# A decoder layer's front end rebuilt: modulation columns as row sums, context in two halves

## The chip, the cores and the metric

The kernel runs on one Trainium2 chip, on 8 cores at once, each with its own copy of all weights to read. A core has TensorE (matrix products, into PSUM), VectorE, ScalarE and GpSimd, and SyncE, whose queue issues nearly all transfers here. The time is device microseconds of the slowest core. Cores 0 to 3 are one die, 4 to 7 the other.

## What is computed

One layer of a hybrid decoder for 1024 tokens of width 1024. Cut to what matters here:

```
mod = silu(c) @ w_mod + b_mod                 # 6 parts of 1024
sh_m, sc_m, ga_m, sh_f, sc_f, ga_f = split(mod, 6)
h = rmsnorm(x, g_pre_mix) * (1 + sc_m) + sh_m
u = h @ w_in                                  # conv, q, six k/v projections, gates
y_conv = rmsnorm(short_conv(u_conv)); y_attn = rmsnorm(nsa(q, k.., v.., gates))
x = x + ga_m * rmsnorm(concat(y_conv, y_attn) @ w_out, g_post_mix)
h = rmsnorm(x, g_pre_ffn) * (1 + sc_f) + sh_f
x = x + ga_f * rmsnorm((silu(h @ w_gate) * (h @ w_up)) @ w_down, g_post_ffn)
```

The attention has three branches: compressed blocks, selected blocks and a window. All is float32. Products that need it are taken in three parts: each operand is split in a rounded high part and the rest, and hi x hi, hi x lo and lo x hi are summed.

## The kernel before, in words

Every core computes 128 tokens of the result (its own tile, the last of its context) and holds the 1024 tokens up to them as context. The k and v projections run over the whole context on every core, the q and conv projections, the output and the feed-forward part over the own tile only.

**Transfers.** All weights are laid out on the host in blocks of 128 x 2048 (1 MB). STREAM lists them in the order in which SyncE's queue issues them; RAW_AT gives each its place among six buffers in raw (and a few others later), and the queue waits before a block until its place's last block has been used. The queue is in order, so all later blocks wait too. The first blocks are m01 0 and 1 (modulation weights of the shift and scale), then the eight tiles of context x (512 KB each), then a (a k tile's 384 columns of three k/v projections, 192 KB) and m01 in turn, kw and v (the other k/v projections), eight blocks m25, wc1, q, and c (conv projections).

**Modulation.** The first two parts of mod are needed as columns (one value per partition). mod_first adds eight weight blocks of 128 x 512, each scaled by a column of silu(c), into acc; mod_first_sum on TensorE sums acc over partitions by matmuls with a vector of ones; mod_first_vec makes sh1 and a1. One round serves two of the eight k tiles. Parts 3 and 4 (PARTS), for the feed-forward part, are added up by mod_later into macc of 128 x 1024 in the same way, beside the v items, and column_sums sums them on TensorE (16 matmuls each) into sh2 and a2. Parts 2 and 5 are needed as rows and stay as they are.

**First pass.** ScalarE squares each context tile (with the row's sum), GpSimd takes the root, VectorE scales the tile by it. TensorE transposes (x_transpose) one k tile of 512 tokens into one PSUM bank; ScalarE makes hn from it (scale a1, bias sh1), then its rounded copy hhi; VectorE makes the rest, hlo. That is a chunk (k, hf); there are 16, in the order k, then half. first_pass multiplies a chunk by the three column groups of a block, three matmuls each. TensorE's order for chunk i is: first_pass(i, 0), x_transpose(i + 2), first_pass(i, 1), first_pass(i, 2). The a block is split by ScalarE (split_hi) and VectorE (split_lo) into whi and low before its first chunk. hlo is made for each chunk by itself.

**After it.** The kw item in two parts, eight v items, the gate, the compression (wc1), four q items; then ORDER, a list written out by rule, interleaves attention with the conv projections (the c blocks, line 1331). c block 0 goes to the place of m25 block 7, whose second step mod_later(7, 1) stands in VectorE's program behind the gate item.

**GpSimd** builds the distance tables: iotas and padding masks first, then the roots, then a copy of hn's last columns for each k tile (hown), with one table each behind those of k = 1, 2 and 3.

Of the kernel before, what the change touches and what calls it, by code (L numbers as in the profile page):

```python
# [19 lines left out]
P = 128  # L20
# [31 lines left out]
A_COLS = 3 * P  # L52
KW_EL = DT * (P + NG)
CHUNKS = [(c, min(HALF, D_FF - c)) for c in range(0, D_FF, HALF)]
STREAM = [("m01", 0, BLK, "mod"), ("m01", 1, BLK, "mod"), ("a", 0, A_COLS, "split"), ("m01", 2, BLK, "mod"),
          ("m01", 3, BLK, "mod")]
for _k in range(1, DT):
    STREAM.append(("a", _k, A_COLS, "split"))
    if _k + 3 < DT:
        STREAM.append(("m01", _k + 3, BLK, "mod"))  # L60
# [67 lines left out]
M01_STEPS, M25_STEPS = 4, 2  # L128
# [14 lines left out]
VECS = [("c", DT), ("b_sh", DT), ("b_sc", DT), ("g1", DT), ("g2", DT), ("gc", CT), ("ga", CT), ("cw0", CT),  # L143
# [107 lines left out]
def build(nc, dram, out):  # L251
    keep = ExitStack()
    with keep:
# [10 lines left out]
        macc_own = sb("macc_own", [P, D])  # L264
        whi = sb("whi", [P, S, BLK], F32R)
# [4 lines left out]
        b1 = sb("b1", [P, DT])  # L270
        sh1 = sb("sh1", [P, DT])
# [40 lines left out]

        blocks = zone([("raw", [P, R, BLK], F32)], [("low", [P, R, BLK], F32R)])
# [28 lines left out]
        z3 = zone([("padm", [P, SEQ], F32), ("padc", [P, N_CMP], F32), ("acc", [P, 2, HALF], F32)],  # L342
# [33 lines left out]
        x_in = [sem(f"x_in{t}") for t in range(TT)]  # L376
        raw_in = [sem(f"raw_in{s}") for s in range(R_HN + 1)]
# [5 lines left out]
        mod_acc, mod_sum, mod_vec = sem("mod_acc"), sem("mod_sum"), sem("mod_vec")  # L383
# [72 lines left out]
        def _(sp):  # L456
            sp.dma_start(vec[:], dram["vec"]).then_inc(vec_in, 16)
            for n, (kind, i, w, use) in enumerate(STREAM):
# [25 lines left out]
                if n == 1:  # L484
                    for t in range(TT):
                        sp.dma_start(xin[:, t, :], dram["x_ctx"][t]).then_inc(x_in[t], 16)
# [19 lines left out]
        def _(pool):  # L506
# [8 lines left out]
            ch.inc(nc.gpsimd.iota(dist_sel[:], pattern=[[-1, SEQ]], base=OWN0, channel_multiplier=1,  # L515
                                  allow_small_or_imprecise_dtypes=True))
# [8 lines left out]
            ch.inc(nc.gpsimd.iota(nz[:], pattern=[[0, 1]], base=0, channel_multiplier=1,  # L525
                                  allow_small_or_imprecise_dtypes=True))
            pool.wait_ge(vec_in, 16)
# [25 lines left out]
            for t in range(TT):  # L553
                pool.wait_ge(x_sq, t + 1)
                nc.gpsimd.tensor_scalar(ss[:, t:t + 1], ss[:, t:t + 1], EPS, 1.0, ALU.add, ALU.mult).then_inc(x_ms, 1)
                pool.wait_ge(x_ms, t + 1)
                nc.gpsimd.tensor_tensor(rstd[:, t:t + 1], ss[:, t:t + 1], half_neg[:, 0:1], ALU.pow
                                        ).then_inc(x_rstd, 1)


            for k in range(DT):
                pool.wait_ge(hn_done, 2 * k + 2)
                nc.gpsimd.tensor_copy(hown[:, k, :], hn[:, k % 2, SEQ - NCV:SEQ]).then_inc(hown_ok, 1)
                if k == 1:
                    table(dist_win, [[-1, NWIN]], OWN0 - WIN0, padm[:, WIN0:])
                elif k == 2:
                    table(dist_cmp, [[-CMP_STRIDE, N_CMP]], OWN0 - (CMP_STRIDE - 1), padc[:])
                elif k == 3:
# [3 lines left out]
            pool.wait_ge(mod_sum, DT // 2)  # L572
# [5 lines left out]
            def part_start(part):  # L578

                if part >= 2:  # L580
                    pool.wait_ge(macc_sum, part - 1)
                elif part == 0:

                    pool.wait_ge(xt_ps, 2 * DT)
                nc.gpsimd.memset(macc[part][:], 0.0).then_inc(macc_zero, 1)
                pool.wait_ge(macc_zero, part + 1)
                pool.dma_start(macc[part][0:1, :], dram["b25"][part:part + 1, :]).then_inc(brow_in[part % 2], 16)

            part_start(0)
            part_start(1)  # L590
# [58 lines left out]
        def _(act):  # L649
# [8 lines left out]

            act.wait_ge(vec_in, 16)
            nc.scalar.activation(siluc[:], vcol("c"), ACT.Silu).then_inc(silu_c, 1)  # L660

            for t in range(TT):
                act.wait_ge(x_in[t], 16)
                if t >= 2:
                    act.wait_ge(x_sq, t - 1)
                nc.scalar.activation(hn[:, t % 2, :], xin[:, t, :], ACT.Square, scale=D ** -0.5, accum_out=ss[:, t:t + 1]
                                     ).then_inc(x_sq, 1)
            act.wait_ge(x_sq, TT)

            for k in range(DT):  # L670
                split_hi(AT["a", k])
                if k % 2 == 0:
                    act.wait_ge(mod_vec, k // 2 + 1)
                for hf in range(2):
                    i = 2 * k + hf
                    cols = slice(hf * HALF, (hf + 1) * HALF)
                    act.wait_ge(xt_ps, i + 1)
                    if k >= 2:
                        act.wait_ge(h_lo, i - 3)
                        act.wait_ge(hown_ok, k - 1)  # L680
# [916 lines left out]
```

## Time and profile before

| | us |
|---|---|
| three runs | 349.44, 350.47, 360.27 |
| median | 350.47 |
| span of the profiled execution, slowest core (core 0) | 346.4 |
| spans of the eight cores | 336.7 to 346.4 |
| TensorE busy on core 0 | 299.3 (86%) |
| VectorE | 248.9 (72%) |
| ScalarE | 183.6 (53%) |
| GpSimd | 82.2 (24%) |
| moved by the DMA engines | 84.40 MB, mean 244 GB/s |

The span goes from the first to the last instruction of a core; it is one execution, while the runs are others, with what lies around the span. Engines in the rows: PE is TensorE's matmuls, PEld its weight loads, DVE is VectorE, ACT ScalarE, POOL GpSimd, SPq SyncE's queue. The granted clock is that of TensorE, 1.00 being 2.4 GHz and 0.50 being 1.2 GHz. L12 is line 12 of the kernel.

### The profile page before, as it was taken

The page shows a single profiled execution, that of the slowest core. Times are in us where ns is not written, and L with a number is a line of the kernel's source. Part 1 is how long each engine was busy: PE and PEld are TensorE (multiplying, and loading weights), DVE is VectorE, ACT ScalarE, POOL GpSimd, SP SyncE. Part 2 cuts the span into 40 slices and gives each one's busy share as a digit, 9 for nine tenths or more (in the row PEclk, how much of TensorE's full clock was granted, in tenths as well). Part 3 has the DMA queues.
Part 4 walks back from the last instruction along what each step waited for, and adds up shares of the span by engine and source line. Part 5 has one row for each costly group of instructions (what it writes and reads, how often), then busy time and mean ns, then how long its engine had stood idle before and what let it go on. Part 6 is the DMA issues. An engine that isn't in the chain of part 4 may idle for free.

```text
span 346.4 us, 4605 instructions; the slowest of 8 cores (336.7 to 346.4 us)
## 1 busy us (share of the span) xinstructions
PE 299.3 (86%) x1700; PEld 248.0 (72%) x1700; DVE 248.9 (72%) x388; ACT 183.6 (53%) x283; POOL 82.2 (24%) x136
## 2 busy tenths in 40 slices
PE   0258597999999999599999989978999999978993
PEld 0225486888999999589988967435788888956682
DVE  1757878734777726178989987953589988979972
ACT  1376154564952162144457877054877777745730
POOL 8661404005001001089764530120000000000000
PEclk9999789899999899899999999998999999999999
DMA  7998653298199908999998003369999999999501
GB/s 214 306 345 298 213 152 93 95 315 293 45 298 291 344 6 262 305 340 348 343 351 358 5 0 121 121 173 324 318 341 357 345 343 343 355 309 379 236 1 61
DMA packets 14118, 84.40 MB, mean 244 GB/s; under 512 B 1808, under 2 KB 2960, under 8 KB 5008
## 3 DMA queue, kind: packets, MB, share of 16 engines
q1 hardware_dynamic: 13968, 84.10, 72.1%
q8 instruction: 13, 0.21, 0.2%
q14 instruction: 9, 0.07, 0.1%
q0 software_dynamic: 128, 0.02, 0.0%
HBM read 83.58 MB, written 0.52 MB: 243 GB/s over the span
## 4 chain that ended last, share of the span: by engine, by line
PE 63%; DVE 14%; DMA 9%; issue 5%; ACT 5%; SPq 2%; POOL 2%; DVEq 0%; POOLq 0%; ACTq 0%
PE ps L1191 13%; PE ps L1193 13%; PE ps L1192 13%; PE ps L1331 6%; DMA xin<-in_x_ctx 5%; DMA raw<-in_c 4%; PE ps L1310 3%; PE ps L1398 3%; DVE macc_own L913 3%; DVE acc L891 2%; PE ps L1202 2%; PE ps L1360 2%; DVE low L875 1%; PE ps L1440 1%; PE ps L1379 1%
## 5 line engine op out<-in xcount | busy, mean ns | idle before, releaser
L875 DVE TENSOR_TENSOR low<-raw,whi 128x2048 fp32r<-128x2048 f32 (+3 forms) x23 | 36.9, 1604 | 7.1 <-ACT whi L657 7.0
L657 ACT ACTIVATE whi<-raw 128x2048 fp32r<-128x2048 f32 (+3 forms) x23 | 31.5, 1368 | 11.1 <-PE ps L1193 8.9
L1331 PE MATMUL ps<-hown,raw 128*128 128x130 f32 (+1 forms) x224 | 29.0, 286 | 4.0 <-DMA raw<-in_c 4.0
L1331 PEld LDWEIGHTS ps<-hown,raw 128*128 128x128 f32 x224 | 27.6, 199 | 4.7 <-DMA raw<-in_c 4.3
L1191 PE MATMUL ps<-hhi,whi 128*128 128x512 f32 (+1 forms) x64 | 26.7, 416 | 2.3 <-DVE hlo L938 2.3
L633 POOL TENSOR_SCALAR ms_own<-ms_half 128x1 f32<-128x1 f32 x2 | 0.6, 308 | 111.1 <-ACT osum L805 111.1
L778 ACT ACTIVATE pth<-ps 128x512 fp32r<-128x512 f32 (+2 forms) x32 | 17.2, 539 | 18.1 <-PE ps L1398 17.9
L1191 PE MATMUL ps<-whi,h2hi 128*128 128x512 f32 (+1 forms) x64 | 25.8, 403 | 0.0
L1192 PE MATMUL ps<-hlo,whi 128*128 128x512 f32 (+1 forms) x64 | 25.0, 391 | 0.0
L1193 PE MATMUL ps<-hhi,low 128*128 128x512 f32 (+1 forms) x64 | 24.8, 388 | 0.0
L681 ACT ACTIVATE hn<-ps,sh,a 128x512 f32<-128x512 f32 x16 | 12.4, 777 | 22.9 <-PE ps L1202 18.1
L1193 PE MATMUL ps<-whi,h2lo 128*128 128x512 f32 (+1 forms) x64 | 24.3, 379 | 0.0
L891 DVE SCALAR_TENSOR_TENSOR acc<-raw,siluc,acc 128x512 f32<-128x512 f32 x28 | 23.2, 828 | 0.9
L770 ACT ACTIVATE prob<-prob,smin 128x64 f32<-128x64 f32 (+2 forms) x24 | 18.4, 768 | 7.8 <-DVE smin L1056 7.8
L938 DVE TENSOR_TENSOR hlo<-hn,hhi 128x512 fp32r<-128x512 f32 x16 | 12.4, 774 | 13.5 <-ACT hhi L684 13.5
L1076 DVE TENSOR_TENSOR ptl<-ps,pth 128x512 fp32r<-128x512 f32 (+2 forms) x32 | 19.7, 618 | 2.3 <-ACT pth L778 2.0
L602 POOL TENSOR_SCALAR prob<-prob,wgt 128x64 f32<-128x64 f32 (+2 forms) x24 | 18.6, 789 | 9.7 <-DVE wgt L1070 9.7
L875 DVE TENSOR_TENSOR low<-raw,whi_kv 128x2048 fp32r<-128x2048 f32 x8 | 18.3, 2289 | 3.1 <-ACT whi_kv L657 3.1
L1213 PE MATMUL ps<-ones,acc 128*128 128x1 f32 x32 | 5.6, 296 | 17.1 <-DVE acc L891 17.1
L1192 PE MATMUL ps<-low,h2hi 128*128 128x512 f32 (+1 forms) x56 | 20.2, 360 | 0.0
L1191 PE MATMUL ps<-whi,hhi 128*128 128x256 f32 (+2 forms) x72 | 19.9, 276 | 0.0
L1193 PE MATMUL ps<-whi,hlo 128*128 128x256 f32 (+2 forms) x72 | 19.9, 276 | 0.0
(236 smaller groups left out, 854.0 us busy)
## 6 DMA issues: line engine op xcount, KB each, us to landing
raw<-in_m SPq DMA_DIRECT2D x21, 1024.0 KB, 7.1
raw<-in_gu SPq DMA_DIRECT2D x12, 1024.0 KB, 15.9
raw<-in_dn SPq DMA_DIRECT2D x8, 1024.0 KB, 18.4
raw_kv<-in_gu SPq DMA_DIRECT2D x6, 1024.0 KB, 17.5
raw<-in_c SPq DMA_DIRECT2D x5, 1024.0 KB, 18.4
xin<-in_x_ctx SPq DMA_DIRECT2D x8, 512.0 KB, 14.6
raw_cmp<-in_gu SPq DMA_DIRECT2D x4, 1024.0 KB, 11.6
raw<-in_q SPq DMA_DIRECT2D x2, 1024.0 KB, 7.7
```

Of the source, the lines that this page charges most:

```text
L602: r = nc.gpsimd.tensor_scalar(v, v, wgt[:, u % 2, s:s + 1], 1.0, ALU.mult, ALU.mult)
L657: nc.scalar.activation(hi_block(n), raw_block(n), ACT.Copy).then_inc(w_hi, 1)
L681: nc.scalar.activation(hn[:, k % 2, cols], ps[:, B_T, :], ACT.Identity, scale=a1[:, k:k + 1], bias=sh1[:, k:k + 1]).then_inc(hn_done, 1)
L770: nc.scalar.activation(v, v, ACT.Exp, bias=smin[:, u % 2, s:s + 1], scale=-1.0, accum_out=ssumexp[:, u % 2, s:s + 1]).then_inc(e_done, 1)
L778: nc.scalar.activation(pth[0:n_, m % NPB, 0:w], ps[0:n_, B_PT + m % NPT, 0:w], ACT.Copy).then_inc(pt_hi, 1)
L875: nc.vector.tensor_tensor(lo_block(n), raw_block(n), hi_block(n).bitcast(F32), ALU.subtract).then_inc(w_lo, 1)
L891: nc.vector.scalar_tensor_tensor(a, w, siluc[:, r:r + 1], a, ALU.mult, ALU.add).then_inc(mod_acc, 1)
L1076: nc.vector.tensor_tensor(ptl[0:n_, m % NPB, 0:w], ps[0:n_, B_PT + m % NPT, 0:w], pth[0:n_, m % NPB, 0:w].bitcast(F32), ALU.subtract).then ...
L1191: nc.tensor.matmul(dst, shi, mhi, start=start, stop=False)
L1192: nc.tensor.matmul(dst, shi, mlo, start=False, stop=False)
L1193: return nc.tensor.matmul(dst, slo, mhi, start=False, stop=stop)
L1331: r = nc.tensor.matmul(dst, w[:, j % 2, k, :], hown[:, k, NCV - width:NCV], start=(k == 0), stop=(k == DT - 1))
```

## The change

1. **First two parts of mod.** Their weights are laid out transposed: in block m01 k the 128 output columns of k tile k lie on the partitions, 1024 inputs along each, for the shift and the scale. silu(c) is put on all partitions as a row (cbs): a row of c is loaded, spread by two matmuls with ones, and passed through Silu by ScalarE. VectorE's mod_col multiplies 128 x 1024 by cbs and sums along the row straight into the column, with the bias as starting value. mod_first does this twice and makes a1 by one small product, for one k tile. acc, mod_first_sum and mod_first_vec go.
2. **Parts 3 and 4** the same way (mod_second), in the slots that mod_later had; column_sums goes from TensorE and VectorE. mod_later(7, 1) stands ahead of the gate item.
3. **Order of transfers.** vec, a row of c and context tiles 0 to 3 first; then m01 0 to 7, each with its a block behind it; tiles 4, 5 behind block 1 and tiles 6, 7 behind block 2. The a blocks have their own room (araw) and no longer take places in raw; their halves are ahi1 and alow.
4. **Order of the first pass.** FIRST: the first half of k = 0, 1, 2, then the second half of k = 0, 1, 2, then both halves of k = 3 to 7. Tiles 0 to 3 are scaled by VectorE, tiles 4 to 7 by ScalarE (x_late). Transposes alternate between two banks, hn has four slots of 512. For k >= 3 hlo is made once for both halves (h_lo_both).
5. GpSimd takes the roots of tiles 0 to 3 ahead of the iotas, those of 4 to 7 ahead of the masks; tables come behind the copies of k = 2, 3, 4. whi shares its room with ahi1, so kw's split waits for four a blocks to be used and v's for all eight. Warm-up matmuls go from 4 to 3 and 4.

```diff
+FIRST = [(0, 0), (1, 0), (2, 0), (0, 1), (1, 1), (2, 1)] + [(k, hf) for k in range(3, DT) for hf in range(2)]
+POS = {kh: n for n, kh in enumerate(FIRST)}
+X_AFTER = {1: (4, 5), 2: (6, 7)}
-STREAM = [("m01", 0, BLK, "mod"), ("m01", 1, BLK, "mod"), ("a", 0, A_COLS, "split"), ("m01", 2, BLK, "mod"),
...
+STREAM = [("m01", _k, BLK, "mod") for _k in range(DT)]
...
+            sp.dma_start(raw_hn[0:1, 0:D], dram["crow"]).then_inc(crow_in, 16)
+            for t in range(4):
+                sp.dma_start(xin[:, t, :], dram["x_ctx"][t]).then_inc(x_in[t], 16)
...
+                if kind == "m01":
+                    sp.dma_start(araw[:, i, :], dram["a"][i]).then_inc(a_in[i], 16)
+                    for t in X_AFTER.get(i, ()):
...
+            x_square(0)
+            x_square(1)
+            for hf in range(2):
+                act.wait_ge(cb_ps, hf + 1)
+                nc.scalar.activation(cbs[:, hf * HALF:(hf + 1) * HALF], ps[:, B_T[hf], :], ACT.Silu).then_inc(cb_ok, 1)
+            x_square(2)
+            x_square(3)
+            a_hi_block(0)
+            h_chunk(0, 0)
+            a_hi_block(1)
+            h_chunk(1, 0)
+            x_square(4)
+            x_square(5)
+            x_scale(4)
+            x_scale(5)
+            a_hi_block(2)
+            x_square(6)
+            x_square(7)
+            h_chunk(2, 0)
+            x_scale(6)
+            x_scale(7)
+            a_hi_block(3)
+            for k in range(3):
+                h_chunk(k, 1)
+            for k in range(3, DT):
+                if k > 3:
+                    a_hi_block(k)
+                h_chunk(k, 0)
+                h_chunk(k, 1)
...
+            def mod_col(n, j, dst, init):
+
+                if j == 0:
+                    wait_raw(dve, n)
+                w = raw_block(n)[:, j * D:(j + 1) * D]
+                nc.vector.tensor_tensor_reduce(w, w, cbs[:], 1.0, init, ALU.mult, ALU.add, dst).then_inc(mod_acc, 1)
+
+            def mod_first(k):
+
+                n = AT["m01", k]
+                mod_col(n, 0, sh1[:, k:k + 1], vcol("b_sh", k))
+                mod_col(n, 1, sc1[:, k:k + 1], b1[:, k:k + 1])
+                dve.wait_ge(mod_acc, mod_steps_before(n) + 2)
+                nc.vector.tensor_tensor(a1[:, k:k + 1], sc1[:, k:k + 1], vcol("g1", k), ALU.mult).then_inc(mod_vec, 1)
...
+            def h_lo_both(k):
+
+                p = POS[k, 0]
+                dve.wait_ge(h_hi, p + 2)
+                nc.vector.tensor_tensor(hlo[:, k, :], hn[:, p % 4:p % 4 + 2, :].rearrange("p b n -> p (b n)"),
+                                        hhi[:, k, :].bitcast(F32), ALU.subtract).then_inc(h_lo, 2)
...
+            for k in range(3):
+                mod_first(k)
+                a_lo_block(k)
+                h_lo_chunk(k, 0)
+            mod_first(3)
+            a_lo_block(3)
+            for k in range(3):
+                h_lo_chunk(k, 1)
+            for k in range(4, DT):
+                mod_first(k)
+                a_lo_block(k)
+                h_lo_both(k - 1)
+            h_lo_both(DT - 1)
...
             mod_later(7, 0)
+            mod_later(7, 1)
...
             item_lo(("gate", 0))
-            mod_later(7, 1)
...
+            def x_transpose(p):
+
+                k, hf = FIRST[p]
+                if hf == 0:
+                    pe.wait_ge(xn_ok, 4)
+                else:
+                    pe.wait_ge(x_late, 4)
...
+            for p in range(2 * DT):
+                first_pass(p, 0)
+                if p + 2 < 2 * DT:
+                    x_transpose(p + 2)
+                first_pass(p, 1)
+                r = first_pass(p, 2)
...
-                if t == TT - 2:
-                    column_sums(0)
...
-                    column_sums(1)
```

## Rows read from the trace of the kernel before

**Rows 1.** The page's 40 slices of the span, TensorE: busy tenths

```profile
PE   0258597999999999599999989978999999978993
```

**Rows 2.** View of cores: span and mean granted clock

```profile
core 0: 346.4 us, clock 0.969
```

**Rows 3.** Chain of waits in order of time: start us, us, what

```profile
6.68 17.39 DMA xin<-in_x_ctx
...
26.44 0.76 DVE xin L925
```

**Rows 4.** Timeline, core 0, TensorE: start, us, line, operation [idle before <-releaser]

```profile
28.41 0.47 PE L1191 MATMUL ps<-hhi,whi 128*128 128x512 f32 x1 [0.50 <-DVE hlo L938]
...
39.32 1.86 PE L1213 MATMUL ps<-ones,acc 128*128 128x1 f32 x8 [2.03 <-DVE acc L891]
...
58.81 0.92 PE L1202 MATMUL ps<-ident,xin 128*128 128x128 f32 x4 [2.07 <-ACT hn L681]
...
62.94 0.60 PE L1202 MATMUL ps<-ident,xin 128*128 128x128 f32 x4
...
65.46 0.60 PE L1202 MATMUL ps<-ident,xin 128*128 128x128 f32 x4
...
82.21 0.40 PE L1193 MATMUL ps<-hhi,low 128*128 128x512 f32 x1
```

**Rows 5.** Timeline, core 0, ScalarE

```profile
13.48 1.06 ACT L666 ACTIVATE hn<-xin 128x1024 f32<-128x1024 f32 x1 [10.54 <-DMA xin<-in_x_ctx]
...
66.10 0.78 ACT L681 ACTIVATE hn<-ps,sh,a 128x512 f32<-128x512 f32 x1 [1.08 <-PE ps L1202]
66.91 0.64 ACT L684 ACTIVATE hhi<-hn 128x512 fp32r<-128x512 f32 x1
67.55 0.53 ACT L657 ACTIVATE whi<-raw 128x384 fp32r<-128x384 f32 x1
```

**Rows 6.** Timeline, core 0, VectorE

```profile
54.10 2.62 DVE L888 TENSOR_SCALAR acc<-raw,siluc 128x512 f32<-128x512 f32 x1
...
73.46 0.69 DVE L938 TENSOR_TENSOR hlo<-hn,hhi 128x512 fp32r<-128x512 f32 x1 [1.78 <-ACT hhi L684]
74.07 0.55 DVE L875 TENSOR_TENSOR low<-raw,whi 128x384 fp32r<-128x384 f32 x1
...
79.80 1.43 DVE L875 TENSOR_TENSOR low<-raw,whi 128x1216 fp32r<-128x1216 f32 x1 [0.56 <-ACT whi L657]
...
118.69 1.29 DVE L913 SCALAR_TENSOR_TENSOR macc_own<-raw,siluc,macc_own 128x1024 f32<-128x1024 f32 x1
...
127.88 1.28 DVE L913 SCALAR_TENSOR_TENSOR macc_own<-raw,siluc,macc_own 128x1024 f32<-128x1024 f32 x1
...
138.36 0.75 DVE L1056 CUSTOM_DVE_ANT_0 prob<-ps,dist_win,smin 128x512 f32<-128x512 f32 x1 [0.59 <-PE ps L1379]
```

**Rows 7.** Timeline, core 0, GpSimd

```profile
53.72 2.72 POOL L550 TENSOR_TENSOR dist_sel<-dist_sel,padm 128x1024 f32<-128x1024 f32 x1
```

**Rows 8.** Timeline, core 0, TensorE, 100 to 215 us

```profile
108.80 1.84 PE L1270 MATMUL ps<-ones,macc_kv 128*128 128x1 f32 x16
...
129.31 1.92 PE L1270 MATMUL ps<-ones,macc_own 128*128 128x1 f32 x16
...
144.02 3.57 PE L1331 MATMUL ps<-hown,raw 128*128 128x130 f32 x16 [3.52 <-DMA raw<-in_c]
```

**Rows 9.** Timeline, core 0, SyncE's queue

```profile
129.19 0.33 SPq L483 DMA_DIRECT2D raw<-in_c  x1
```

**Rows 10.** Stretches, core 0, two rows, then core 2: busy by engine, PEclk, DMA, GB/s

```profile
40.00:46.00 6.00, 6.00 (x24) 5.13 (x24) 3.98 (x9) 1.41 (x2) 0.00 (x0) 0.55 0.59 175
58.00:64.00 6.00, 5.19 (x20) 4.37 (x21) 4.89 (x8) 3.65 (x6) 0.29 (x1) 0.72 0.09 24
...
58.00:64.00 6.00, 5.52 (x31) 4.65 (x31) 4.89 (x8) 4.33 (x7) 0.55 (x1) 1.00 0.38 126
```

**Rows 11.** Timeline, core 2, TensorE

```profile
58.48 0.63 PE L1202 MATMUL ps<-ident,xin 128*128 128x128 f32 x4 [2.06 <-ACT hn L681]
```

More of the change, by code:

```diff
@@ L376, in build @@
         x_in = [sem(f"x_in{t}") for t in range(TT)]
+        a_in = [sem(f"a_in{k}") for k in range(DT)]
+        crow_in, cb_ps, cb_ok = sem("crow_in"), sem("cb_ps"), sem("cb_ok")
+        ah_ok, al_ok, a_done = sem("ah_ok"), sem("al_ok"), sem("a_done")
+        col_acc, a2_ok, x_late = sem("col_acc"), sem("a2_ok"), sem("x_late")
         raw_in = [sem(f"raw_in{s}") for s in range(R_HN + 1)]
@@ L513, in _, with table, x_root @@
             nc.gpsimd.memset(ones[:], 1.0).then_inc(consts, 1)
+            def table(dist, pattern, base, pad):
+                ch.wait()
+                ch.inc(nc.gpsimd.affine_select(out=dist[:], in_=dist[:], compare_op=ALU.is_ge, fill=BIG, base=base,
+                                               pattern=pattern, channel_multiplier=1))
+                if dist is dist_win:
+                    ch.wait()
+                    ch.inc(nc.gpsimd.affine_select(out=dist[:], in_=dist[:], compare_op=ALU.is_ge, fill=BIG,
+                                                   base=WINDOW - 1 - (OWN0 - WIN0), pattern=[[1, NWIN]],
+                                                   channel_multiplier=-1))
+                ch.wait()
+                nc.gpsimd.tensor_tensor(dist[:], dist[:], pad, ALU.add).then_inc(tables, 1)
+            def x_root(t):
+                pool.wait_ge(x_sq, t + 1)
+                nc.gpsimd.tensor_scalar(ss[:, t:t + 1], ss[:, t:t + 1], EPS, 1.0, ALU.add, ALU.mult).then_inc(x_ms, 1)
+                pool.wait_ge(x_ms, t + 1)
+                nc.gpsimd.tensor_tensor(rstd[:, t:t + 1], ss[:, t:t + 1], half_neg[:, 0:1], ALU.pow
+                                        ).then_inc(x_rstd, 1)
+            ch.wait()
+            for t in range(4):
+                x_root(t)
             ch.inc(nc.gpsimd.iota(dist_sel[:], pattern=[[-1, SEQ]], base=OWN0, channel_multiplier=1,
@@ L526, in _ @@
                                   allow_small_or_imprecise_dtypes=True))
+            for t in range(4, TT):
+                x_root(t)
             pool.wait_ge(vec_in, 16)
@@ L1228, in first_pass @@
                              hlo[:, k, cols], k == 0, k == DT - 1)
             pe.wait_ge(consts, 2)
-            mod_first_sum(0)
+            pe.wait_ge(crow_in, 16)
+            for hf in range(2):
+                nc.tensor.matmul(ps[:, B_T[hf], :], ones[0:1, :], raw_hn[0:1, hf * HALF:(hf + 1) * HALF], start=True,
+                                 stop=True).then_inc(cb_ps, 1)
+            pe.wait_ge(xn_ok, 1)
+            for _i in range(WARM_1[0]):
+                nc.tensor.matmul(ps[:, B_WARM_1, :], ident[:], xin[:, 0, 0:HALF], start=True, stop=True)
@@ L1232, in _ @@
             x_transpose(0)
[L1234 removed]
+            x_transpose(1)
+            for _i in range(WARM_1[1]):
                 nc.tensor.matmul(ps[:, B_WARM_1, :], ident[:], xin[:, 0, 0:HALF], start=True, stop=True)
[L1236 to L1246 removed]
+            for p in range(2 * DT):
[4 more added lines that the diff above has]
+                r = first_pass(p, 2)
+                if FIRST[p][1]:
+                    r.then_inc(a_done, 1)
@@ L1260, in item_start @@
                 return ps[:, B_ITEM[n], :]
-            def column_sums(part):
-                if part == 0:
-                    pe.wait_ge(cin_ok, 8)
-                else:
-                    pe.wait_ge(macc_read, 1)
-                pe.wait_ge(mod_acc, mod_steps_before(AT["m25", 4 * part + 3] + 1))
-                for k in range(DT):
-                    r = nc.tensor.matmul(ps[:, B_MC, k:k + 1], macc[part][:, k * P:(k + 1) * P], ones[:, 0:1],
-                                         start=True, stop=True)
-                r.then_inc(macc_sum, 1)
             nkw, nv = AT["kw", 0], AT["v", 0]
@@ L1542, in laid_out, with col_tile @@
     conv_at = [s * D_CONV + j * P for j in range(CT) for s in range(3)]
-    m01 = [np.stack([rows(w_mod, 4 * h, 4, s * D + k * P, P) for k in (2 * q, 2 * q + 1) for s in range(2)], 2)
-           for q in range(DT // 2) for h in range(2)]
+    mt = w_mod.T
+    def col_tile(part, k):
+        return mt[part * D + k * P:part * D + (k + 1) * P]
+    m01 = [np.stack([col_tile(part, k) for part in range(2)], 1) for k in range(DT)]
     a = [np.stack([rows(w_in, k, 1, c0, P) for c0 in kv_at[:3]], 2) for k in range(DT)]
@@ L1553, in laid_out @@
     cv = [np.stack([rows(w_in, 0, DT, conv_at[t], P) for t in (2 * i, 2 * i + 1)], 1) for i in range(6)]
-    m25 = [rows(w_mod, 2 * r, 2, part * D, D) for part in PARTS for r in range(4)]
+    m25 = [np.stack([col_tile(part, 2 * r + j) for j in range(2)], 1) for part in PARTS[:2] for r in range(4)]
+    m25 += [rows(w_mod, 2 * r, 2, part * D, D) for part in PARTS[2:] for r in range(4)]
     wo = [rows(w_out, 4 * kh, 4, s * HALF, HALF) for kh in range(2) for s in range(2)]
```

274 lines of the change are left out of this document (106 added, 168 removed).

## The prediction, made before the changed kernel ran

> **What bounds the kernel now.** I read four views in this order. The page's slices of TensorE come first [rows 1]: it is busy nine tenths or more from slice 6 on, and the slices that fall short are the first six (one slice is 8.66 us), a few in the middle and the last. The view of cores [rows 2] gives the span to reckon with. The chain of waits [rows 3] says what the first 28 us are: context tiles in flight until 24.09 us, then the last one's square, root and scaling. The timelines by engine [rows 4 to 9] and a table of stretches [rows 10] give the durations. The first projection matmul starts at 28.41 us, and the first pass (16 chunks, a chunk being one 512-token half of one k tile) ends at 82.45 us, the start of its last matmul plus the 0.23 from one start to the next [rows 4]. A chunk takes 2.52 us at full clock (transposes at 62.94 and 65.46), so 16 are 40 us of these 54; the other 14 are idle time and half clock. From 82.5 to 135 us TensorE hardly idles, so what starts that stretch earlier or shortens it counts in full. Then it waits 3.52 us for c block 1 [rows 8].
>
> **What the profile's time is.** Sums are made against core 0's span, 346.4 us; the median of the runs is 350.47, so 4.1 us lie around it and are added at the end.
>
> **Start of the first pass.** Four context tiles now come first. In the trace the first context tile (with two weight blocks, 2.6 MB in all) is there at 13.48 us [rows 5], the eighth (6.3 MB) at 24.09 [rows 3]: 3.7 MB in 10.6 us, 346 GB/s. By that line the fourth tile lands near 12.0 us, modulation block 0 near 15.0, the eighth tile (now 7.9 MB) near 28.8, block 3 near 31.9. ScalarE has two Silu halves between its squares; the fourth square ends near 13.9. From landing to scaled took 3.1 us for the last tile (24.09 to 26.44 and 0.75 more) [rows 3], of which 1.2 is the square; so the fourth tile is scaled at 15.8. Then VectorE makes a column pair: two products with row sums over 128x1024. No row has this operation at this size. A two-input subtract of it would be 1.23 (below); the multiply-add of 128x1024 took 1.29; the same kind of reduction over 128x512 took 0.75, twice that is 1.5 [rows 6]. I take 1.3, nearest to the row of equal size, and with the small product and its wait 2.8 us a pair (2.6 to 3.3). Pair 0 is done at 18.6, ScalarE's hn and hhi take 1.46 [rows 5], the low part 0.69 [rows 6]: TensorE starts at 20.9 us, 7.5 us earlier than now.
>
> **Why the lead is lost at once.** Pair 1 ends at 23.6, its hn and hhi at 25.1. Between first_pass(1, 0) and the rest of that chunk TensorE now has x_transpose(3), the first of the second half, which waits for x_late. ScalarE gets there after four squares at 1.1, four scalings at 1.06 (priced as the square of that size), one split of 0.53 and one h chunk of 1.46 [rows 5]: with 0.3 of waits, 36.0 us. TensorE stands from about 26 to 36 and restarts at half clock: transposes 0.92, as after 58.81 [rows 4], and six matmuls at twice 0.23 less a little, 2.6, to 39.5. Four chunks of 2.52 end at 49.6. The low parts for them come in time: (0, 1) at 40.5 behind pair 3, (1, 1) at 43.0, (2, 1) at 45.5, wanted at 42.0, 44.5 and 47.1.
>
> **The loop from k = 3 on.** This decides. For k >= 3 the low part is made for both halves at once (h_lo_both), so chunk (k+1, 0) can't start until the transposes of (k+1, 1) have gone all the way round, and these stand behind first_pass of (k, 1). ScalarE puts the split of the next a block behind the second hhi, and VectorE waits for that split before h_lo_both. From the start of k to the start of k+1: chunk (k, 0) 2.52; three matmuls of (k, 1) 0.69; transposes to hn 0.64 (65.46 to 66.10) [rows 4, 5]; hn and hhi 1.46; a split 0.53; step to VectorE 0.08; its a_lo 0.53; h_lo_both over 128x1024, between 0.69 (512) and 1.43 (1216), on their line 1.23 [rows 6]; step to TensorE 0.15. Sum 7.83 us, of which TensorE works 5.04. VectorE's pair (2.8) fits into the rest and costs nothing; with that cover gone it would add itself whole. In the kernel before, the low part is made chunk by chunk, ready 3.5 us after a chunk starts and wanted after 5.0, so nothing shows. The first such round starts with transposes at 47.8 (0.69 into the chunk that starts at 47.1) and lets k = 3 begin at 52.4. Three rounds give 75.9; the last has no a block, 6.7, so 82.6; two chunks without transposes 4.2: 86.8 us against 82.5, +4.3. The table sum on GpSimd takes 2.72 us [rows 7], and VectorE's scaling beside it took 2.62 where it needs about 0.5 [rows 6]. It now falls on h_lo_both(4): 0 to 2.1; I take 1. Together +5.3.
>
> **The clock.** Each round leaves TensorE idle for 2.8 us, five times (before k = 3 to 7). After the idle 2.07 us that end at 58.81 core 0's granted clock was 0.72 over the next stretch of 6 us, which is 3.4 us at 1.2 instead of 2.4 GHz and a loss of 1.7 [rows 4, 10]; core 2 kept 1.00 after 2.06 us [rows 10, 11]. So after 2.8 us most restarts, not all, are at the low clock, and what is lost lies ahead of the transposes, on the loop. Bounds 0 and 5 x 1.7 = 8.5; the slowest core counts, so I take four of five, +6.8. The Trainium skill (TensorE: Matmul & The Clock Gate, HAM oscillation) describes a kernel that waits in every K tile and restarts cold in every one; by it the term would be 8.5 and the sum 1.7 us longer.
>
> **What the change takes away later.** The column sums on TensorE go: 1.84 and 1.92 us for 16 matmuls each [rows 8], 1.8 each from start to next start, both in stretches without idle time: -3.6. The second step of m25 block 7 no longer stands behind the gate: it ran from 127.88 to 129.16, its predecessor ended at 119.98 [rows 6]. c block 0 goes to its place and left at 129.19 [rows 9], with all later blocks behind it in SP's queue. It can now leave 7.9 us earlier against TensorE's work, and c block 1 lands before it is wanted (at 346 GB/s block 2 as well, within 1 us). So the 3.52 us go [rows 8], and a wait of 0.5 for block 0, and the half-clock restart behind them, 3.57 us for 16 matmuls that take 1.95 otherwise, with 0.3 for the next: -5.9, at the least the waits alone, -4.0. The reductions that take the place of multiply-adds beside the v items cost the same. GpSimd's later start of cin (1.0 us) lies under ScalarE's split of v. SP's new issues (five a blocks ahead of kw, and one row of c) are 0.4 us each, under transfers of 3 us a block; no wait.
>
> **Sum:** 346.4 + 5.3 + 6.8 - 3.6 - 5.9 = 349.0, and 4.1 around it: **353 us**, 0.8% above before.
>
> **Rivals.**
> A. The same loop, the clock stays up: 346.4 + 5.3 - 9.5 + 4.1 = 346 us. For it: core 2 [rows 11]. Against: core 0, and this idle time is longer.
> B. The loop is not there: transposes run far enough ahead and TensorE is the bound from 36 us on. The pass ends at 49.6 + 25.2 - 0.7 = 74.1, -8.4: 346.4 - 8.4 - 9.5 + 4.1 = 333 us, faster by 5%. For it: TensorE's own work per k is only 5.04 us. Against: the order of the instructions, which leaves one chunk of lead.
> C. The clock stays low through chunk (k, 0) and the first matmuls of (k, 1), as it did behind the idle time before 39.32: 0.55 over the stretch from 40 to 46 us [rows 4, 10]. Then 3.2 us more per round instead of 1.7, over five 16: 346.4 + 5.3 + 16 - 9.5 + 4.1 = 362 us, slower by 3.4%. It decides when four or more restarts stay low so long. For it: little work between two idle times, as there. Against: 58.81.
> D. The reductions cost 1.5: pairs 0 and 1 start the pass 0.8 us later, the rest hides: 354.
>
> **How the numbers follow.** Forecast with D: 0.45. A: 0.23. B: 0.12. C: 0.20. The range leaves out B and the top third of C, 0.19: from 342 (A with TensorE's restart 2 us and h_lo_both's rounds 0.4 us shorter each) to 363. The likeliest case alone: 349 to 358. A measurement of this kernel can tell about 2%, 7 us, so under 343.5 is faster and over 357.5 slower. Faster: B, a third of A, a tail of the forecast: 0.24. Slower: C and a little: 0.21. Within: 0.55.
>
> **What would show it.** The first projection matmul at 20 to 22 us; a hole on TensorE from about 26 to 36 that ends with x_transpose, released by ScalarE's scaling; from there starts of k 7.8 us apart, or 9.5 with half clock, each after 2.8 us idle and released by VectorE's hlo of 128x1024; the end of the first pass at 87 to 95 us; no wait over 1 us for c block 1. Starts of k 5 us apart would mean B. A start of the pass after 24 us, reductions over 1.5 us, or c block 1 still awaited for 3 us would break single terms.

## The result, and the profile after

The changed kernel takes **356.77 us** (median of 5 runs, 354.88 at the least) against 349.57 for the kernel before in the same comparison: ratio 1.0177, with a 95% interval of 1.0134 to 1.022. In a later comparison it was 352.79 against 350.68, ratio 1.0114 (1.0021 to 1.0207). Medians are over all runs, ratios over the fast ones alone, because in some runs, of either kernel, the cores of one die get a lower clock and the time is some per cent longer. The changed kernel is slower by one to two per cent; the forecast was 353.0 and 0.8%. Its profiled execution is that of the first comparison, with core 5 the slowest:

```profile
core: us from the first to the last instruction, mean granted TensorE clock
core 0: 349.5 us, clock 0.940
core 1: 351.6 us, clock 0.938
core 2: 347.8 us, clock 0.961
core 3: 353.4 us, clock 0.938
core 4: 351.8 us, clock 0.939
core 5: 353.9 us, clock 0.933
core 6: 350.4 us, clock 0.954
core 7: 348.6 us, clock 0.957
```

Against [rows 2] the slowest span grew by 7.5 us. The front end is in TensorE's timeline of core 5. L1276 are the transposes of a tile, L1260 the first of the three matmuls of a block; the bracket is the idle time ahead of the instruction and what ended it:

```profile
20.63 0.47 PE L1260 MATMUL ps<-hhi,ahi 128*128 128x512 f32 x1 [0.50 <-DVE hlo L994]
...
36.84 1.11 PE L1276 MATMUL ps<-ident,xin 128*128 128x128 f32 x4 [10.46 <-ACT xin L689]
...
53.56 0.47 PE L1260 MATMUL ps<-hhi,ahi 128*128 128x512 f32 x1 [2.54 <-DVE hlo L1001]
54.33 0.60 PE L1276 MATMUL ps<-ident,xin 128*128 128x128 f32 x4
...
58.41 0.60 PE L1276 MATMUL ps<-ident,xin 128*128 128x128 f32 x4
...
65.06 0.62 PE L1260 MATMUL ps<-hhi,ahi 128*128 128x512 f32 x1 [4.65 <-DVE hlo L1001]
66.33 1.05 PE L1276 MATMUL ps<-ident,xin 128*128 128x128 f32 x4
...
69.93 0.60 PE L1276 MATMUL ps<-ident,xin 128*128 128x128 f32 x4
...
74.35 0.47 PE L1260 MATMUL ps<-hhi,ahi 128*128 128x512 f32 x1 [2.42 <-DVE hlo L1001]
...
83.62 0.47 PE L1260 MATMUL ps<-hhi,ahi 128*128 128x512 f32 x1 [2.42 <-DVE hlo L1001]
84.38 0.60 PE L1276 MATMUL ps<-ident,xin 128*128 128x128 f32 x4
...
86.89 0.60 PE L1276 MATMUL ps<-ident,xin 128*128 128x128 f32 x4
...
90.49 0.47 PE L1260 MATMUL ps<-hhi,ahi 128*128 128x512 f32 x1 [1.60 <-DVE hlo L1001]
...
94.65 0.30 PE L1260 MATMUL ps<-hhi,whi 128*128 128x320 f32 x1
```

The pass starts 7.8 us earlier than in [rows 4], stands 10.46 us for ScalarE's scaling, and then goes round the loop: k = 3 to 7 start at 53.56, 65.06, 74.35, 83.62 and 90.49. The row with 128x320 is the first behind the pass; it stood at 82.45 before, so the pass ends 12.2 us later. Two transposes of one tile are 2.51 us apart at full clock (84.38 to 86.89) and 3.6 to 4.1 in the three rounds before. Cores 2 and 6 show the same pattern. On cores 0, 1, 3, 4 and 7 there is no slow stretch behind the start of k = 3, a longer one behind that of k = 4 and one behind that of k = 6 (core 0 starts at 53.52, 63.44, 73.72, 81.42 and 89.89). Their passes end at 94.1 to 95.5 all the same. What makes the round that ends at 65.06 so long stands on VectorE and GpSimd (L1001 is h_lo_both, L942 a reduction, L540 the table's addition):

```profile
15.59 1.28 DVE L942 CUSTOM_DVE_ANT_0 raw<-raw,cbs,vec 128x1024 f32<-128x1024 f32 x1
...
61.56 3.35 DVE L1001 TENSOR_TENSOR hlo<-hn,hhi 128x1024 fp32r<-128x1024 f32 x1
...
72.98 1.22 DVE L1001 TENSOR_TENSOR hlo<-hn,hhi 128x1024 fp32r<-128x1024 f32 x1
```

```profile
61.31 2.52 POOL L540 TENSOR_TENSOR dist_sel<-dist_sel,padm 128x1024 f32<-128x1024 f32 x1
```

The stretch in which the lateness should have been paid back (x32 and x16 are rows of that many matmuls; L1359 works on the wc blocks, L1380 on the own and context blocks):

```profile
127.54 6.67 PE L1359 MATMUL ps<-cin,raw_hn 128*128 128x129 f32 x32 [0.66 <-DMA raw_hn<-in_wc]
...
137.63 3.74 PE L1380 MATMUL ps<-hown,raw 128*128 128x128 f32 x32
141.88 3.84 PE L1380 MATMUL ps<-hown,raw 128*128 128x128 f32 x32
145.96 2.00 PE L1380 MATMUL ps<-hown,raw 128*128 128x130 f32 x16
148.26 1.95 PE L1380 MATMUL ps<-hown,raw 128*128 128x130 f32 x16
150.44 2.00 PE L1380 MATMUL ps<-hown,raw 128*128 128x130 f32 x16
153.21 1.95 PE L1380 MATMUL ps<-hown,raw 128*128 128x130 f32 x16
```

In the kernel before, core 0, the same places (the first wc block, the first and the fourth c block) stand here:

```profile
116.01 5.46 PE L1310 MATMUL ps<-cin,raw_hn 128*128 128x129 f32 x32
...
135.79 2.06 PE L1331 MATMUL ps<-hown,raw 128*128 128x130 f32 x16 [0.49 <-DMA raw<-in_c]
...
148.48 1.95 PE L1331 MATMUL ps<-hown,raw 128*128 128x130 f32 x16
```

The wait of 3.52 us for a c block [rows 8] is gone; a new one of 0.66 for a wc block is there. Last, TensorE's waits behind 285 us, and the stretches of the end:

```profile
PE ps L1532 <- DVE aa L1233: 2.3, 1, 2.3
PE ps L1260 <- DVE low_kv L934: 2.1, 1, 2.1
```

```profile
280.00:300.00 20.00, 20.00 (x94) 16.56 (x93) 17.82 (x11) 15.38 (x11) 0.00 (x0) 1.00 1.00 336
300.00:320.00 20.00, 17.18 (x97) 14.80 (x96) 16.88 (x12) 10.73 (x8) 0.00 (x0) 0.94 0.99 324
320.00:340.00 20.00, 17.87 (x65) 13.68 (x64) 15.61 (x12) 11.21 (x8) 0.00 (x0) 0.81 0.71 247
340.00:354.00 14.00, 8.20 (x32) 6.45 (x30) 4.84 (x5) 1.75 (x3) 0.86 (x2) 0.77 0.10 38
```

The column ahead of the last two is the granted clock: 0.81 and 0.77 over the last 34 us. On core 0 of the kernel before it was 1.00 up to 340 us, and so it was here on cores 2, 6 and 7. Of these, core 6 ended its first pass 0.5 us later than core 5 (95.11) and its span 3.5 us earlier (350.4).

### The profile page after: what moved, and what is told of

Its sections match the earlier page's. It is cut to its first block, busy times and chain, and to the rows that moved or that the text cites. A ratio compares the mean times of both kernels' runs of the same rounds, so it can differ in the third digit from the quotient of the medians.

```text
span 353.9 us, 4498 instructions; the slowest of 8 cores (347.8 to 353.9 us)
## 1 busy us (share of the span) xinstructions
PE 302.2 (85%) x1646; PEld 246.1 (70%) x1646; DVE 241.5 (68%) x391; ACT 187.8 (53%) x289; POOL 80.0 (23%) x132
## 4 chain that ended last, share of the span: by engine, by line
PE 50%; DMA 10%; DVE 7%; POOL 3%; ACT 3%; issue 2%; DVEq 0%; POOLq 0%; SPq 0%; ACTq 0%
PE ps L1260 9%; PE ps L1262 9%; PE ps L1261 9%; DMA raw_kv<-in_dn 7%; PE ps L1380 7%; DMA raw_hn<-in_wc 3%; PE ps L1359 3%; PE ps L1444 3%; PE ps L1407 2%; PE ps L1486 1%; PE ps L1426 1%; PE ps L1370 1%; PE ps L1487 1%; PE ps L1425 1%; DVE ptl L1145 1%
## 5 line engine op out<-in xcount | busy, mean ns | idle before, releaser
L934 DVE TENSOR_TENSOR low<-raw,whi 128x2048 fp32r<-128x2048 f32 (+2 forms) x15 | 32.4, 2160 | 9.1 <-ACT whi L676 9.1
L1260 PE MATMUL ps<-hhi,ahi 128*128 128x512 f32 x48 | 23.2, 482 | 16.2 <-DVE hlo L1001 13.6
L676 ACT ACTIVATE whi<-raw 128x2048 fp32r<-128x2048 f32 (+2 forms) x15 | 27.2, 1811 | 10.7 <-PE ps L1262 8.7
L1380 PE MATMUL ps<-hown,raw 128*128 128x130 f32 (+1 forms) x224 | 27.4, 276 | 0.0
L1380 PEld LDWEIGHTS ps<-hown,raw 128*128 128x128 f32 x224 | 26.2, 191 | 0.5
L1260 PEld LDWEIGHTS ps<-hhi,ahi 128*128 128x128 f32 x48 | 10.4, 217 | 20.9 <-issue 19.4
L1260 PE MATMUL ps<-whi,h2hi 128*128 128x512 f32 (+1 forms) x64 | 24.7, 386 | 0.0
L829 ACT ACTIVATE prob<-prob,smin 128x64 f32<-128x64 f32 (+2 forms) x24 | 18.4, 767 | 7.1 <-DVE smin L1125 7.1
L942 DVE CUSTOM_DVE_ANT_0 raw<-raw,cbs,vec 128x1024 f32<-128x1024 f32 x16 | 20.8, 1307 | 1.4 <-DMA raw<-in_m 1.3
L942 DVE CUSTOM_DVE_ANT_0 raw<-raw,cbs,b 128x1024 f32<-128x1024 f32 x16 | 21.5, 1359 | 0.0
L1261 PE MATMUL ps<-hlo,ahi 128*128 128x512 f32 x48 | 21.3, 444 | 0.0
L1262 PE MATMUL ps<-hhi,alow 128*128 128x512 f32 x48 | 21.0, 438 | 0.0
L1276 PE MATMUL ps<-ident,xin 128*128 128x128 f32 x64 | 10.6, 294 | 11.6 <-ACT xin L689 10.5
```

The source lines that it names most:

```text
L676: nc.scalar.activation(hi_block(n), raw_block(n), ACT.Copy).then_inc(w_hi, 1)
L829: nc.scalar.activation(v, v, ACT.Exp, bias=smin[:, u % 2, s:s + 1], scale=-1.0, accum_out=ssumexp[:, u % 2, s:s + 1]).then_inc(e_done, 1)
L934: nc.vector.tensor_tensor(lo_block(n), raw_block(n), hi_block(n).bitcast(F32), ALU.subtract).then_inc(w_lo, 1)
L942: nc.vector.tensor_tensor_reduce(w, w, cbs[:], 1.0, init, ALU.mult, ALU.add, dst).then_inc(mod_acc, 1)
L1260: nc.tensor.matmul(dst, shi, mhi, start=start, stop=False)
L1261: nc.tensor.matmul(dst, shi, mlo, start=False, stop=False)
```

## The experiments

**Where the forecast is tested.** My theory: the loop (transposes, hn, hhi, the a split, h_lo_both, and back) sets the pass from k = 3 on, and half clock and the table lengthen its rounds. Its rivals: the clock alone, or an end that transfers set whatever the pass does. The changed kernel is the base of every edit. The runs came in three comparisons, e1 to e4, e5 to e7 and e8 to e11, each with the kernel before beside them. In the first all kernels were granted a lower clock (0.87 to 0.92 over the span in the profiles, and the kernel before took 364.4 us), from 240 us on 0.81 to 0.87 on most cores. So of e1 to e4 the places in the first pass are read; of their times only that of e2 has a ratio.

**e1: a block's split earlier (ScalarE).**

```diff
             for k in range(3, DT):
-                if k > 3:
-                    a_hi_block(k)
                 h_chunk(k, 0)
+                if k < DT - 1:
+                    a_hi_block(k + 1)
                 h_chunk(k, 1)
```

> The changed kernel with one move on ScalarE: the split of the next a block stands ahead of the second h chunk of a k, not behind it. Loop theory: the round from k to k+1 loses the split (0.53) and VectorE's a_lo behind it (0.61), so 7.8 becomes 6.7 us where the clock stays up; four such rounds and the way into k = 3, so the first pass ends about 4.5 us earlier (94.7 to 90) and the time falls by 4 to 5 us, to about 352. Rival, VectorE's reductions bound the rounds: starts of k stay 9.3 us apart and nothing changes. Rival, only the clock: rounds shorten by 1.1 but half-clock stretches shift at random, within 2 us of no change.

Measured: 359.2 us. The starts of k came 9.07, 6.90, 6.89 and 6.89 us apart, the last four after 2.05, 1.60, 1.61 and 1.61 us idle, and no transposes were slow in the last three rounds. The pass ended 8.0 us earlier, against 4.5 expected. The split does lie on the loop: a turn at full clock took 6.89 instead of 7.69, and with the way into k = 3 that is 3.2 us. Another 1.7 is the table's: h_lo_both(4) began before GpSimd's addition and took 1.66 us instead of 3.35. The rest, 3.1, is the clock's, with one slow stretch instead of three. Repeated as e9 below. VectorE's row:

```profile
59.99 1.66 DVE L1001 TENSOR_TENSOR hlo<-hn,hhi 128x1024 fp32r<-128x1024 f32 x1 [3.05 <-ACT hhi L709]
```

**e2: the low part of h chunk by chunk, ahead of a_lo (VectorE).**

```diff
                 mod_first(k)
+                h_lo_chunk(k - 1, 0)
+                h_lo_chunk(k - 1, 1)
                 a_lo_block(k)
-                h_lo_both(k - 1)
-            h_lo_both(DT - 1)
+            h_lo_chunk(DT - 1, 0)
+            h_lo_chunk(DT - 1, 1)
```

> The changed kernel with the low part of h made per chunk for k = 3 to 7 as before, and a_lo behind it. Loop theory: no round trip is left on the path, TensorE is the bound from 39.5 us on, starts of k come 5.0 to 5.6 us apart and the first pass ends at 75 to 78 us instead of 94.7; the time falls by 14 to 19 us to 338 to 343, below the kernel before by 2 to 3%. Rival, VectorE is the bound (2.8 + 1.4 + 0.55 us a k and waits): starts of k 6.5 us or more apart, pass ends after 82, time about 347. Rival, a later stage takes the lead back (transfers of the c or the down blocks): pass ends by 78, time still over 347.

Measured: 353.6 us, ratio to before 0.9734 (0.9551 to 0.9917). The row behind the pass stood at 81.04, 14 us earlier; 75 to 78 was expected. One stall over 1 us is left in it, 2.4 us. This is close to rival B's world (TensorE as the bound), and it is reached by undoing one detail of the change. The edit cuts the operation in two and moves it ahead of a_lo; which of the two counts more was not tried. See e10.

**e3: multiplications with zeros in the idle time.** Four more matmuls per k, which add zeros to the sums; nothing else differs.

```diff
             for p in range(2 * DT):
+                if p >= 6 and p % 2 == 0:
+                    for _i in range(4):
+                        nc.tensor.matmul(ps[:, B_WARM_1, :], zeros[:], xin[:, 0, 0:HALF], start=False, stop=False)
                 first_pass(p, 0)
```

> The changed kernel with four matmuls by a zero matrix (they add nothing to the sums) in each of the five idle times ahead of k = 3 to 7. Clock theory: the idle time falls from 2.5 to about 0.6 us, the granted clock stays 1.00, the rounds of 9.3 become 7.9 (the one with the table work 11.5 becomes 10.0), pass ends at about 90 instead of 94.7, time lower by 4 to 5 us. If the half clock has nothing to do with these idle times, the rounds stay 9.3; if the matmuls delay the chunk, they grow by up to 1.

Measured: 367.9 us. All transposes behind k = 4 took 0.60 us and were 2.52 apart, so the clock was up, but rounds were 8.48 us (66.57, 75.05, 83.53): the zeros themselves take longer than the idle time they fill. The row behind the pass stood at 95.42, against 94.65. On none of the eight cores were transposes slow from k = 3 on, while in the changed kernel each core had two or three slow stretches. This shows that the half clock came from the idle time. The expected gain of 4 to 5 us did not come.

**e4: the table behind the pass (GpSimd).**

```diff
-                elif k == 4:
+                elif k == DT - 1:
                     table(dist_sel, [[-1, SEQ]], OWN0, padm[:])
```

> The changed kernel with GpSimd's table for the selected branch made behind the last copy (k = 7) and not behind that of k = 4. If its work beside VectorE is what made the low part of k = 4 take 3.35 us, that one takes 1.2 and the round 9.4 instead of 11.5: time lower by 2 us. If GpSimd's work is harmless: no change. If it is late for cin now: the v items start later, up to 2 us slower.

Measured: 365.0 us. The round from k = 3 to 4 was 9.4 us instead of 11.5. h_lo_both took 1.22 up to k = 6; that of k = 7, now beside the addition, took 1.67.

**e5: tiles 4 to 7 scaled by VectorE.** It takes x_scale(4) to x_scale(7) out of ScalarE's order and puts them behind mod_first(2) and ahead of mod_first(3) on VectorE.

```diff
                 mod_first(k)
+                if k == 2:
+                    x_scale(4)
+                    x_scale(5)
                 a_lo_block(k)
                 h_lo_chunk(k, 0)
+            x_scale(6)
+            x_scale(7)
             mod_first(3)
```

> The changed kernel with context tiles 4 to 7 scaled by VectorE, which idles from 29.3 to 34.7 us, and not by ScalarE. If ScalarE's list holds the transposes of the second half until 36.8 us, they start at 32.5 to 34 now, k = 3 starts about 3 us earlier and the time falls by 2.5 to 3.5 us (the loop behind it is unchanged). Rival, the landing of tile 7 is the bound: under 1 us of gain. Rival, VectorE's pair 3 becomes late and eats it: k = 3 starts where it did.

Measured: 353.55 us, ratio 1.0065 (1.0011 to 1.0119). The hole on TensorE ended at 35.37 instead of 36.84, the pass 1.3 us earlier. That is less than half of the 3 us expected: x_scale(6) and x_scale(7) stand behind the low part of (2, 0) on VectorE, which waited for ScalarE's rounded copy until 32.52. The gap to the changed kernel's ratio (1.0177 and 1.0114 in its two comparisons) has the right sign; its size is not settled.

**e6: m25 block 7's second step behind the gate again.** This undoes the one part that I held to be a gain of 5.9 us.

```diff
             mod_later(7, 0)
+            item_lo(("gate", 0))
             mod_later(7, 1)
...
-            item_lo(("gate", 0))
```

> The changed kernel with one part undone: the second step of m25 block 7 stands behind the gate item again. If its place was worth what the prediction gave it (3 to 6 us of waits for c blocks), the time rises by 3 to 6 us and TensorE waits for c block 1 again, 2 us or more. If c block 0 is issued by something else by then (q items, the queue), the time stays within 1 us.

Measured: 360.09 us, ratio 1.0313 (1.0225 to 1.04). On core 2, the slowest, SyncE's queue shows c block 0 leaving 8.3 us later than in the changed kernel (131.91), though the pass ended within 0.4 us of the same time:

```profile
140.26 0.33 SPq L496 DMA_DIRECT2D raw<-in_c  x1
```

and TensorE's waits for c blocks between 105 and 170 us are back: 3.9 to 7.4 us on each core, where the changed kernel had none on seven cores and 3.1 on core 2. On core 2 here:

```profile
PE ps L1380 <- DMA raw<-in_c: 5.5, 2, 3.3
PE ps L1380 <- DMA raw_cmp<-in_c: 0.8, 1, 0.8
```

The changed kernel did not run in this comparison. Against its two ratios, 1.0177 and 1.0114, 1.0313 is 4.8 or 7.0 us more, with an interval of 3 us either way. So the early second step is worth about what was forecast, and the transfer of the c blocks follows VectorE's release of the buffer.

**e7: e1, e2, e4 and e5 together.**

> The changed kernel with four cures at once: a split early, low parts by chunk, scaling of tiles 4 to 7 on VectorE, the selected table late. Loop theory: TensorE runs without a break from about 34 us, pass ends at 71 to 74 us, 21 to 23 us ahead of the changed kernel; the time 334 to 340, 3 to 4% under the kernel before. Rival, a later stage takes the lead back: over 344.

Measured: **336.53 us, ratio 0.9621 (0.9564 to 0.9677)**: 3.8% faster than the kernel before. TensorE, from k = 3 to the pass's end:

```profile
50.82 0.47 PE L1263 MATMUL ps<-hhi,ahi 128*128 128x512 f32 x1 [1.14 <-DVE hlo L990]
51.58 0.60 PE L1279 MATMUL ps<-ident,xin 128*128 128x128 f32 x4
54.09 0.60 PE L1279 MATMUL ps<-ident,xin 128*128 128x128 f32 x4
...
69.25 0.60 PE L1279 MATMUL ps<-ident,xin 128*128 128x128 f32 x4
...
76.20 0.41 PE L1263 MATMUL ps<-hhi,whi 128*128 128x320 f32 x1 [0.85 <-DVE low L930]
```

Eight transposes lie 2.5 us apart with nothing between: TensorE is the bound, as rival B had it. The row behind the pass is at 76.20, after a wait of 0.85 for a weight block's low part: 6.2 us ahead of the kernel before, though later than the 71 to 74 expected.

**e8 to e11: the changed kernel once more, with e1, e2 and e4 beside it** in one comparison, the kernel before at 350.68.

> The changed kernel once more, beside the kernel before on this chip. What is open is its end: in its first profile the feed-forward ended with a wait of 2.1 us for a down block that had taken 24.2 us to land, and the granted clock was 0.81 over the last 40 us on four or five cores, so that 12.2 - 3.6 - 5.9 = 2.7 us of forecast loss became 7.5. If that comes from the kernel (its cores reach the feed-forward within 2.4 us of each other, where before they were 15 us apart), the profile again shows in_dn landings of 21 to 24 us at the median and clocks near 0.8 at the end, and the ratio to before is again 1.015 to 1.022. If it comes from the one execution, the last stretch shows 1.00 and landings as before (18.4 us), and the ratio is 1.00 to 1.01. The first pass should show the same rounds in either case: 11.5, 9.3, 9.3 (or 7.8 where the clock stays up) and 6.9 us.

> The scalar split of a(k+1) ahead of the second h chunk, now beside the changed kernel and the kernel before on one chip. In an earlier pair of profiles the rounds went from 11.5, 9.3, 9.3 and 6.9 to 9.1, 6.9, 6.9 and 6.9 and the first pass ended 8 us earlier. If the time of the whole follows the first pass, this kernel is 7 to 8 us below the changed kernel (349 against 356.8). If the pass is hidden by transfers behind it (the context blocks, the expert blocks, the down blocks of the feed-forward), the gain is under 3 us and waits on context blocks come back between 130 and 160 us.

> The low part of h made per chunk, with a's split behind it: the loop between VectorE, ScalarE and TensorE is shortened so that TensorE has something to multiply after half the rows. The first pass ended 14 us earlier in an earlier profile. If the whole follows, 343 us or less on this chip (ratio to before 0.98). If transfers take over, less than 8 of the 14 us appear, and a wait for a weight or context block stands where the idle of the first pass was.

> The selected table's addition moved behind the last tile of the first pass. By the trace, the operation of VectorE on the low part takes 3.35 us beside it and 1.2 to 1.3 without: one round shortens from 11.5 to 9.4 us. By my forecast's term the table costs 1 us; by the traces 2.1. Expected: 2 us below the changed kernel, that is a ratio to before 0.006 lower; if the addition was hidden, no difference.

| kernel | row behind the pass | us | ratio to before, interval |
|---|---|---|---|
| e8, the changed kernel | 94.50 | 352.79 | 1.0114, 1.0021 to 1.0207 |
| e9, a split early | 86.34 | 345.95 | 0.9907, 0.9851 to 0.9964 |
| e10, low part by chunk | 80.25 | 340.91 | 0.9755, 0.9675 to 0.9836 |
| e11, table late | 91.37 | 353.27 | 1.0132, 1.0047 to 1.0217 |

For e9 and e10 the whole follows the pass: 8.2 us at the row, 6.8 in the time (7.2 by the ratios); 14.3 at the row, 11.9 in the time (12.5 by the ratios). So the pass counts nearly in full, and the rival that transfers set the end falls: an eighth to a sixth of the gain is lost behind it. The one stall left in e10 (2.35 us, before 64.45) goes with the table, and e7, with the table moved, has none there. VectorE's a_lo of 128x384, 0.55 elsewhere, ran beside the addition:

```profile
58.32 2.75 DVE L986 TENSOR_TENSOR alow<-araw,ahi 128x384 fp32r<-128x384 f32 x1
```

For e11 the round was 9.3 us and the row 3.1 us earlier, but the time shows nothing of it. Its interval is 3 us either way, and its profile had the granted clock near 0.81 from 310 us on in cores 0, 1, 6 and 7. A gain of 2 us can be neither shown nor refuted so.

e8 settles what the end of the profile after was. Core 0, the slowest, in the stretches from 300 us:

```profile
300.00:310.00 10.00, 7.72 (x60) 7.36 (x59) 8.48 (x7) 5.06 (x6) 0.00 (x0) 1.00 1.01 333
310.00:320.00 10.00, 8.87 (x39) 6.99 (x38) 8.40 (x6) 6.81 (x5) 0.00 (x0) 1.00 0.99 310
320.00:330.00 10.00, 9.38 (x41) 7.06 (x40) 9.35 (x7) 6.38 (x6) 0.00 (x0) 1.00 0.98 335
330.00:340.00 10.00, 10.00 (x42) 7.63 (x41) 9.62 (x7) 4.90 (x3) 0.00 (x0) 1.00 0.42 141
```

The same kernel, full clock to 340 us on every core, and a slowest span of 349.8, 3.4 us over that of the kernel before. So the low clock at the end isn't a fixed part of the changed kernel. The down blocks did land late again (20.8 us at the median on core 0, 18.4 before), with waits of 1.1 and of 0.5 to 1.0 us on every core.

## Why the prediction was right, and where its terms were off

The mechanism held: an earlier start that is lost at once, a loop that TensorE waits for five times, half clock behind part of the waits, and a partial repayment by the c blocks. The size came out 3.8 us above the forecast. Point by point, on core 5:

- **Start of the pass.** 20.9 forecast, 20.63 measured. The reductions took 1.28 each where I took 1.3, so rival D falls.
- **The hole.** From 26 to 36.0 forecast; it ended at 36.84, released by ScalarE's scaling as said. ScalarE's scalings took 1.13 to 1.15, priced at 1.06. With what followed, k = 3 started at 53.56 instead of 52.4: 1.2 too late.
- **The loop.** 7.83 us a round forecast. The rounds at full clock in e4 were 7.68 and 7.70 us; the last one of the changed kernel, without an a block, was 6.87 against 6.7. e1 takes the split off and gets 6.9; e2 breaks the loop and gets TensorE's own 5.04 in most rounds.
- **The table.** I took 1 us out of 0 to 2.1, and it is the upper end: h_lo_both 3.35 against 1.22, and in e4 and e11 the round is 2.1 and 2.2 us shorter than on core 5 here.
- **The clock.** I took four of five restarts at 1.7 us, 6.8. The trace shows three (behind 53.56, 65.06 and 74.35) at about 1.57 each, 4.7 us; the waits ahead of 83.62 and 90.49, 2.42 and 1.60 us, cost nothing. On the five cores with the other pattern it was two: 2.6 us behind the wait of 4.65, 1.6 behind the second of the waits of 2.42 and nothing behind the first. So the length of a wait alone doesn't decide, but on all eight cores the sum is 4.2 to 4.8 us. Rival A needs none of these and C four or more at 3.2, so both fall for this profile. The Trainium skill (TensorE: Matmul & The Clock Gate, HAM oscillation) tells of a kernel whose waits are longer, about 3 to 5 us, and which restarts cold in every K tile. Only the wait of 4.65 us is like them, and a slow stretch lay behind it on all eight cores. The term of 8.5 applied that to shorter waits, where the trace doesn't agree: in e9, on core 6, none of the last four restarts, after idle times of 2.04, 1.63, 1.61 and 1.61 us, was cold.
- **End of the pass.** 94.6 forecast (86.8 + 1 + 6.8), 94.65 measured: the errors of the last four points, about +1.2, -0.2, +1.1 and -2.1, cancel. That is luck in the sum, not precision of the terms.
- **Column sums, -3.6.** This step failed by more than half. The sums are gone, but 12.2 us of lateness at the pass's end are still 10.2 at the first c block (135.79 before, 145.96 after). Of these 2.0 us, 0.5 is the wait for c block 0, which the forecast books under the c blocks; so the sums gave 1.5. I had put both sums in stretches without idle time and didn't ask what they covered. The first wc block leaves SyncE's queue at 115.42 (103.16 before), behind a modulation block whose buffer a reduction had to free, and takes 12.0 us; without the sum TensorE is there first. It waits 0.66 and then runs the block at low clock: 32 matmuls in 6.67 us, 5.46 before, where part of them was slow too. That the wait brings the low clock is not shown: core 1 had no such wait and took 5.46, core 2 waited 0.64 and took 3.81.
- **The c blocks, -5.9.** From the first of them to the fourth the lateness falls from 10.2 to 4.7 (148.48 before, 153.21 after): -5.5, and with the 0.5 for c block 0 it is -6.0. e6 gives 4.8 or 7.0 by undoing it.
- **From there to the end.** No step of mine expected anything. In the first profile 2.8 more were lost, between 153 us and the end (4.7 to 7.5), where the low clock lay; core 6, without it, ended 3.5 us earlier, and in e8, without it, the slowest span is 3.4 above that of before. The forecast sum in span was 2.6. What lies around the span, 4.1 in the forecast, is 2.9. Both are a median less the span of one execution; the profiled one took 355.68, 1.8 over its span.

So the forecast's 353.0 became 356.8 by +2.1 (nearly all of it the column sums), +2.8 (the end) and -1.2 (around the span), with roundings. What makes the clock fall late in the kernel on some cores is open: it was there on most cores of e7, on four of e11 and on two of e9, in shorter stretches of e10, and, but for 10 us on one core of e5, not in e5, e6 or e8. The changed kernel itself shows it once and once not, so the front end alone doesn't decide it. That the cores now reach the feed-forward closer together (238.0 to 240.5 us, 225.6 to 235.2 before), and so ask for the same transfers at one time, may be why the down blocks land later; no run tried that.

## What to carry to other kernels

Where two engines hand tiles round in a ring, price one whole turn of the ring, not the busy time of its parts; merging two small operations into one of double width (here h_lo_both) saves an overhead but delays the first half, and a ring pays for that delay in every turn. Where work is taken out of a stretch without idle time, look for the transfer that it covered before counting the gain. And try the smallest undoing of a costly detail: the rebuilt front end is slower than the old one by 1 to 2%, and 3.8% faster than it once the low part is made by chunk, the split comes one step earlier, the table moves out and VectorE scales tiles 4 to 7. The first of these alone gave 2.4% (e10).

## What was not expected of the hardware

A two-input operation of VectorE took 3.35 us beside one of GpSimd and 1.22 alone, and one of 128x384 took 2.75 instead of 0.55. Each ended a little less than one length of its own behind GpSimd's addition (61.56 to 64.91 against an end at 63.83; 58.32 to 61.07 against 60.66), as if it had stood until then. In e9 VectorE's operation began first (59.66, addition at 60.33); it took 1.66 and the addition 3.23 instead of 2.52. A restart after an idle time need not start slow: in the round from 53.56 the first matmul and the transposes were at full speed (0.47 and 0.60), and the slow stretch came about a microsecond and a half into the work (granted clock 0.75 over 52 to 58 us); behind the wait of 4.65 us the first matmul was slow at once (0.62, transposes 1.05). And the mean granted clock sat at 0.81 for tens of microseconds on cores 0, 1, 4 and 5 while 2, 6 and 7 kept 1.00 in the same execution (320 to 330 us), with TensorE nine tenths busy; in e8 no core had it.
